# Projection joined with compression, SSM joined with the feed-forward, and the output projection cut in two halves

**Profile.** How to read it: one execution, slowest core, us unless ns; L and a number is a source line. 1 busy time by engine, 2 the same in 40 slices (tenths; PEclk the granted TensorE clock), 3 DMA queues, 4 the chain that set the end, 5 groups by cost and what they waited for, 6 DMA issues and landing times. The chain is left out here.

```text
span 1779.2 us, 29759 instructions
## 1 busy us (share of the span) xinstructions
PE 1611.6 (91%) x11957; PEld 1431.2 (80%) x11958; DVE 1168.8 (66%) x1658; ACT 655.3 (37%) x1071; POOL 879.1 (49%) x641
## 2 busy tenths in 40 slices
PE   7998999789989998878899899999999998889997
PEld 7997999655555554457899889999999997888997
DVE  4895157765444444048132689898999998888876
ACT  6132046545433443212134443333333335433322
POOL 2122100312222111213025588888888889999983
PEclk9999979899999998978989999999999998999998
DMA  7435435123333333561124112222222222344312
GB/s 259 91 120 167 144 148 195 58 66 106 105 120 118 95 95 142 189 191 75 33 55 119 60 48 72 72 81 82 78 73 76 81 76 93 120 144 132 96 48 96
DMA packets 138464, 187.73 MB, mean 106 GB/s; under 512 B 19259, under 2 KB 114019, under 8 KB 136097
## 3 DMA queue, kind: packets, MB, share of 16 engines
q1 hardware_dynamic: 124476, 125.10, 22.6%
q0 software_dynamic: 13200, 60.30, 10.0%
q10 hardware_dynamic: 652, 0.43, 0.1%
HBM read 149.48 MB, written 40.69 MB: 107 GB/s over the span
## 5 line engine op out<-in xcount | busy, mean ns | idle before, releaser
L2772 POOL TENSOR_TENSOR w_rest<-w_raw,w_up 128x1024 fp32r<-128x1024 f32 x88 | 213.2, 2453 | 6.1 <-ACT w_up L2604 4.4
L2467 PE MATMUL ps<-s_up,w_up 128*128 128x258 f32 x704 | 146.6, 290 | 20.8 <-DVE hu L2917 15.5
L2960 DVE SCALAR_TENSOR_TENSOR cv<-hu,ccol,cv 128x1024 f32<-128x1024 f32 x88 | 157.6, 1791 | 1.5 <-ACT cv L2649 0.7
L2765 POOL TENSOR_TENSOR w_raw<-w_raw 128x512 f32<-128x512 f32 x88 | 150.1, 1706 | 13.4 <-DMA w_raw<-in_w_up 8.2
L1577 POOL DMA_INDIRECT unit<-in_cache_kv_sel,rows x64 | 60.5, 946 | 186.7 <-PE ps L1358 97.7
L2563 PE MATMUL ps<-g_up,wd_up 128*128 128x258 f32 x616 | 130.6, 294 | 23.5 <-DVE acc L3018 10.8
L2844 POOL TENSOR_TENSOR wd_rest<-wd_raw,wd_up 128x256 fp32r<-128x256 f32 (+2 forms) x120 | 143.3, 1227 | 4.4 <-ACT wd_up L2679 2.6
L2649 ACT ACTIVATE cv<-hu,ccol 128x1032 f32<-128x1032 f32 x44 | 55.1, 1252 | 241.6 <-DVE hu L2946 241.6
L2467 PE MATMUL ps<-s_rest,w_up 128*128 128x258 f32 x704 | 143.2, 285 | 0.0
L2467 PE MATMUL ps<-s_up,w_rest 128*128 128x258 f32 x704 | 143.1, 285 | 0.0
L1673 DVE TENSOR_REDUCE top<-ps 128x1 f32<-128x384 f32 (+4 forms) x124 | 71.2, 586 | 107.6 <-PE ps L1256 63.2
(11 more groups left out here) (527 smaller groups left out, 4375.5 us busy)
## 6 DMA issues: line engine op xcount, KB each, us to landing
w_raw<-in_w_up SPq DMA_DIRECT2D x44, 512.0 KB, 4.2
g_kept<-cv SPq DMA_DIRECT2D x22, 516.0 KB, 3.1
g_raw<-g_kept SPq DMA_DIRECT2D x22, 516.0 KB, 5.5
wd_raw<-in_w_down SPq DMA_DIRECT2D x88, 128.0 KB, 2.6
unit<-in_cache_kv_win POOLq DMA_DIRECT2D x16, 512.0 KB, 3.8
x_kept<-xT SPq DMA_DIRECT2D x1, 4128.0 KB, 13.2
xT<-x_kept SPq DMA_DIRECT2D x1, 4128.0 KB, 18.4
x_kept_again<-added_row SPq DMA_DIRECT2D x8, 516.0 KB, 3.1
```

The costliest lines, as they stand in the source:

```text
L2467: mm = pe.matmul(k.ps[:, bank + c, 0:HQ], ws[f % 2][:, w, a, :], xs[block][:, a, c * HQ:(c + 1) * HQ], start=(block in OPENS and a == 0 an ...
L2765: pool.tensor_tensor(raw(o), raw(a), raw(b), op).then_inc(w_sum, 1)
L2772: pool.tensor_tensor(group(k.w_rest[f % 2], g), group(k.w_raw[f % 2], g), group(k.w_up[f % 2], g).bitcast(F32), ALU.subtract).then_inc(w_s ...
L2960: dve.scalar_tensor_tensor(k.cv[:, z, 0:SEQ], hu[:, z, 1 - n:SEQ + 1 - n], w, k.cv[:, z, 0:SEQ], ALU.mult, ALU.add)
```

**Timings so far.**

| what | value |
|---|---|
| median of three runs | 1779.04 us |
| the profiled execution | 1780.89 us, span 1779.2 us |
| TensorE matmul busy | 1611.6 us (91%) |
| VectorE, ScalarE, GpSimd busy | 1168.8, 655.3, 879.1 us |
| mean granted clock of TensorE | 0.949 of full speed |

**Reference program.**

```python
z = rmsnorm(x) @ w_in                                  # q, three kv groups, gates, u (the SSM's input)
kv_c = cmp_finish(cmp_partials(kvc_rows, w_cmp), ...)  # compression: blocks of 32 rows, prompt and paged cache
o_nsa = nsa_attend(...)                                # 512 columns
y_ssm = ssm_scan(u, ...)                               # 512 columns
x = x + concatenate([o_nsa, ssm_glu(y_ssm)], axis=-1) @ w_out      # 1024 x 1024
x = ffn_block(x, ...)                                  # up, conv(3), SiLU gate, down
```

**Modification.** Programs: the projection's five engine bodies become functions that the compression program calls first, so that no meeting of the engines stands between them; the first gather of cache rows is issued inside the projection, the others once all projections are through; the tiles of gathered rows are three and not two. The turning of attention, the SSM and the feed-forward become one program in the same way.

The output projection: its half for attention's four input blocks is computed in 24 units of 12 matmuls (block d, column group c), which stand at set places among the SSM's instructions on TensorE: ten before the states' output products are through, two after the turning, two after each of the first three GLU blocks, six at the end. ScalarE copies each unit out of PSUM; the partial rows of the first six blocks go to DRAM and come back. The residual is loaded in eight blocks xs, and GpSimd adds the partial rows to them. The projection's second half, 36 matmuls for each d over the GLU's four blocks, stays in its old place, and the splits of the four GLU blocks stand in the GLU.

The diff, cut to its core:

```diff
@@ projection: the bodies of its five engines become functions @@
-    with nc.Block() as block:
-        @block.sync
-        def _(sp):
+    def project_sync(sp):
...
+        low(9)
+        pool.wait_ge(k.rows_known, 1)
+        pool.wait_ge(k.cw_out, 16)
+        for n in range(2):
+            pool.wait_ge(k.kk_out[n], 32)
+        k.early.gather(pool, 1)
+        low(10)
...
@@ -837,26 +845,34 @@
     k.compress_sems = [k.prompt_in, *tile_in, transposed, moved_act, moved_dve, multiplied, shifted, combined, c_link]
     FILLS, LAG = 8, 2
     width = {0: NP_ROWS}
-    nc.clear_and_free_semaphores(k.project_sems)
+    cache_rows = k.dram["cache_kv_cmp"][0].rearrange("n (r s) x h d -> (n r) (s x h d)", s=SUB)
+
+    def gather(pool, j):
+        pool.indirect_dma_start(tiles[(j - 1) % RING][:].rearrange("n s c d -> n (s c d)"), None, cache_rows,
+                                bass.IndirectOffsetOnAxis(ap=k.rows_of[:, j - 1:j], axis=0)
+                                ).then_inc(tile_in[(j - 1) % RING], 16)
+    k.early.gather = gather
     with nc.Block() as block:
+        @block.sync
+        def _(sp):
+            k.early.sync(sp)
+
         @block.gpsimd
         def _(pool):
-            pool.wait_ge(k.rows_known, 1)
-            rows = k.dram["cache_kv_cmp"][0].rearrange("n (r s) x h d -> (n r) (s x h d)", s=SUB)
-            for b in range(NB):
-                j = b + 1
-                if j >= 3:
-
-                    pool.wait_ge(transposed, FILLS * (j - 1))
-                pool.indirect_dma_start(k.tile[:, j % 2].rearrange("n s c d -> n (s c d)"), None, rows,
-                                        bass.IndirectOffsetOnAxis(ap=k.rows_of[:, b:b + 1], axis=0)
-                                        ).then_inc(tile_in[j % 2], 16)
+            k.early.gpsimd(pool)
+            pool.wait_ge(k.early.projected, k.early.jobs)
+            for j in range(2, NB + 1):
+                if j > RING:
+                    pool.wait_ge(transposed, FILLS * (j - RING + 1))
+                gather(pool, j)
 
         @block.tensor
         def _(pe):
+            k.early.tensor(pe)
+
             def turn(j, f, n):
                 x, quad = f // 4, f % 4
-                tile = k.tile[:, j % 2] if j else k.tile0
+                tile = tiles[(j - 1) % RING] if j else k.tile0
                 for a in range(4):
                     mm = pe.transpose(k.ps[:, f % 4, a * P:a * P + n],
                                       tile[0:n, 4 * quad + a, 2 * x:2 * x + 2, :].rearrange("n h d -> n (h d)"),
...
@@ -877,8 +893,9 @@
                 if j <= NB:
                     if F == 0:
                         pe.wait_ge(k.prompt_in, 5 * 16)
+                        pe.wait_ge(k.early.taken, k.early.takes - 1)
                     elif f == 0:
-                        pe.wait_ge(tile_in[j % 2], 16 * ((j + 1) // 2))
+                        pe.wait_ge(tile_in[(j - 1) % RING], 16 * ((j - 1) // RING + 1))
                     if F >= 4:
 
                         pe.wait_ge(moved_act, F - 3)
@@ -887,6 +904,8 @@
                 if F >= LAG:
                     M = F - LAG
                     j, f = divmod(M, FILLS)
+                    if M == 0:
+                        pe.wait_ge(k.early.taken, k.early.takes)
                     if f == 0 and j >= 2:
 
                         pe.wait_ge(combined, j - 1)
@@ -913,6 +932,8 @@
 
         @block.scalar
         def _(act):
+            k.early.scalar(act)
+
             def shift(j, n):
                 act.wait_ge(multiplied, FILLS * (j + 1))
                 if j >= 2:
...
-def stage_turn_attention(nc, k):
...
@@ recurrent layer: functions that the feed-forward program calls @@
+    FIRST, LATER_PAIRS, LAST_HALVES = 10, 3, 6
+
+    def half_bank(u):
+        if u < FIRST:
+            return 4 + u % 4
+        return (3, 7)[u % 2] if u >= FIRST + 2 else 6 + u % 2
...
+        for d in range(KD):
+            if d + 2 < KD:
+                sp.wait_ge(half_done, 3 * (d + 1))
+                load_wf(d + 2)
+            if d < 6:
+                sp.wait_ge(part_kept, 3 * (d + 1))
+                if d:
+                    sp.wait_ge(part_out, 16 * d)
+                sp.dma_start(partials[d], k.partial[:, d % 2]).then_inc(part_out, 16)
+            if d == 3:
+                sp.wait_ge(tz_done, 1)
+                sp.wait_ge(y_ready, 4)
+                for x in range(4):
+                    load_x(x)
+                sp.wait_ge(h_made, 2)
+                for n in range(2):
+                    sp.dma_start(k.wo_raw[:, n], w_out_rows[:, 4:8, n * P:n * P + P]).then_inc(k.wo_in[n], 16)
+                sp.wait_ge(ends_taken, 1)
+            if 3 <= d < 7:
+                load_partial(d - 3)
+        sp.wait_ge(half_done, 3 * KD)
+        for d in range(4, KD):
+            load_x(d)
+        for d in range(4, 6):
+            load_partial(d)
+
+    def ssm_tensor(pe):
+        for i in range(NT):
+            for a in range(4):
+                mm = pe.transpose(k.ps[:, i, a * P:a * P + P], k.oacc[:, i, a * P:a * P + P], k.ident[:])
+            mm.then_inc(t_turned, 1)
...
+        def halves_of(first, last):
+            for u in range(first, last):
+                d, c = divmod(u, 3)
+                if u == 0:
+                    pe.wait_ge(att_split, 4)
+                if c == 0:
+                    pe.wait_ge(wf_upper, d + 1)
+                    pe.wait_ge(wf_split, d + 1)
+                if 4 <= u < FIRST:
+                    pe.wait_ge(part_kept, u - 3)
+                if u > FIRST + 2:
+                    pe.wait_ge(part_kept, u - 1)
+                bank = half_bank(u)
+                for a in range(4):
+                    for m, (w, x) in enumerate(((k.wf_up, k.att_up), (k.wf_up, k.mix_rest), (k.wf_rest, k.att_up))):
+                        mm = pe.matmul(k.ps[:, bank, 0:TG], w[:, d % 2, a, :], x[:, a, c * TG:c * TG + TG],
+                                       start=(a == 0 and m == 0), stop=(a == 3 and m == 2))
+                mm.then_inc(half_done, 1)
+        pe.wait_ge(s_read, 1)
+        halves_of(0, 3)
+        pe.wait_ge(s_read, 2)
...
+        halves_of(3, 5)
...
+        halves_of(5, 7)
...
+        halves_of(7, 8)
...
+        halves_of(8, FIRST)
...
+        halves_of(FIRST, FIRST + 2)
...
+            if b < LATER_PAIRS:
+                halves_of(FIRST + 2 + 2 * b, FIRST + 4 + 2 * b)
+        halves_of(3 * KD - LAST_HALVES, 3 * KD)
...
+        def add_partial(d):
+            pool.wait_ge(xs_in[d], 16)
+            if d < 6:
+                pool.wait_ge(part_in, 16 * (d + 1))
+            else:
+                pool.wait_ge(part_kept, 3 * (d + 1))
+            pool.tensor_tensor(k.xs[d][:], k.xs[d][:], k.part_back[:] if d < 6 else k.partial[:, d % 2], ALU.add).then_inc(k.xs_ready, 1)
...
+        for d in range(5, KD):
+            wf_low(d)
+            add_partial(d - 5)
+        for d in range(2):
+            pool.wait_ge(k.wo_upper, d + 1)
+            pool.tensor_tensor(k.wo_rest[:, d], k.wo_raw[:, d], k.wo_up[:, d].bitcast(F32), ALU.subtract).then_inc(k.wo_split, 1)
+        add_partial(3)
+        for d in range(4, KD):
...
+    def ssm_vector(dve):
+        link = Link(dve, st_link)
+        for i in range(1, NT, 2):
+            dve.wait_ge(t_turned, i + 1)
+            dve.tensor_copy(k.mixT[:, 0:4, i * P:i * P + P], k.ps[:, i, :].rearrange("p (a q) -> p a q", a=4)).then_inc(t_kept_dve, 1)
+        dve.tensor_copy(k.mixT[:, 0:4, SEQ:TOK], k.osT[:]).then_inc(t_kept_dve, 1)
+        for a in range(4):
+            dve.wait_ge(att_upper, a + 1)
+            dve.tensor_tensor(k.mix_rest[:, a], k.mixT[:, a], k.att_up[:, a].bitcast(F32), ALU.subtract).then_inc(att_split, 1)
...
@@ -2340,8 +2519,10 @@
     with nc.Block() as block:
         @block.sync
         def _(sp):
+            k.front.sync(sp)
+
             def load_wo(d):
-                sp.dma_start(k.wo_raw[:, d % 2], w_out[:, :, d * P:d * P + P]).then_inc(wo_in[d % 2], 16)
+                sp.dma_start(k.wo_raw[:, d % 2], w_out[:, 4:8, d * P:d * P + P]).then_inc(wo_in[d % 2], 16)
 
             def load_up(f, z):
                 sp.dma_start(k.w_raw[f % 2][:, 2 * z:2 * z + 2].rearrange("p b a c -> p (b a) c"),
@@ -2361,8 +2542,7 @@
                 sp.wait_ge(multiplied, f + 1)
...
@@ -2432,21 +2612,25 @@
 
         @block.tensor
         def _(pe):
+            k.front.tensor(pe)
             for d in range(KD):
                 pe.wait_ge(wo_upper, d + 1)
                 pe.wait_ge(wo_split, d + 1)
-                if d >= 2:
+                if d < 2:
+                    pe.wait_ge((k.glu_out, k.sigm)[d], 4)
+                else:
                     pe.wait_ge(o_added, d - 1)
-                for a in range(KD):
+                for a in range(4, KD):
                     if d == 0:
-                        pe.wait_ge(m_split, a + 1)
+                        pe.wait_ge(k.m_split, a - 3)
```

(128 more changed lines are left out.)

1543 lines of the change are left out of this document (754 added, 789 removed).

**Forecast.** TensorE was taken to bound the touched stretches, except at engine meetings and during VectorE's SSM chain. SSM to feed-forward: 82 us instead of 112, 30 less, 5 off for slips; with the first joint about 27 us: 1752 us, range 1737 to 1767.

**Effect.** Change in run time: +0.74%.

The changed kernel took 1790.49 us (median of six runs, 1786.90 to 1793.90) against 1777.82 us before (six runs beside it, 1771.89 to 1779.94): a ratio of 1.0074, with a 95% interval of 1.006 to 1.0089. It is slower by 12.7 us; a gain of 27 us was forecast.

What follows compares the result with a forecast made beforehand.

Steps and rivals of the forecast that it cites:

- The first joint: Between projection and compression: TensorE's 2.98 us standstill shrinks little, as VectorE's last q rows take 2.47 us; gain 1 to 2 us.
- the clock behind it: Behind the joint of projection and compression: the slow clock of 0.54 stays, as the short products of 66 columns stay.
- I expect the GLU to begin when it did.: From SSM to GLU: ten added units and an earlier start of VectorE's chain roughly cancel on TensorE, leaving the GLU's start unchanged.
- ten units of 18 us: Under VectorE's SSM chain: ten units, 18 us, stand where TensorE was said to have idle time.
- a start of that chain that is 8 us earlier: VectorE's SSM chain: starts on half the input products without a meeting of the engines, an estimated 8 us earlier.
- The later units: After the GLU begins: the other fourteen units lengthen what follows by 14 x 1.84 = 26 us.
- The second half: Output projection's remaining half: 44 us of matmuls, plus 12 us of waiting at the third block for GpSimd's sums of partial rows.
- the stop where engines met between the gate and the output projection: Split of the mixed rows between programs: its 5 us of idle TensorE and clock of 0.73 are gone.
- The sentence on the other side: Second half: GpSimd's eight sums and DRAM trips hold every block, units delay the GLU; 1785 us, chance of slower 0.03.

**Why the prediction was wrong.**

The main cause of the outcome is that the change put work on TensorE where TensorE had no idle time for it, and made TensorE wait for queues that run in order. Half of the output projection, the half over attention's channels, became 24 units of 12 matmuls among the SSM's and its gate's instructions. The queues made the loss: with the order of the loads and of GpSimd's work mended and all work kept, the kernel took 1776.91 us, where the changed kernel took 1790.49 us, and the kernel before 1779.58 us beside the one and 1777.82 us beside the other. The loss of 12.7 us became a gain of 2.7 us, and the stage between attention and the up-projection took 254.8 us and not 267.8 us. The units in front of the gate (the GLU) took most of the forecast gain of 27 us: even with the queues mended the gate begins 19.9 us later than before the change, counted from the first product of the turning of attention's output, where the forecast had it begin when it did.

The first joint, of projection and compression, 1 to 2 us. The mechanism was read rightly: TensorE still waits there for VectorE's last q rows (2.9 us where it was 2.98 us), and the clock behind it stays low (0.64 of full speed, 0.54 before). With projection and compression as two programs again, and nothing else undone, the kernel took 1788.3 us. The joint's worth is below what these times resolve (0.3 to 1.6 us by the traces of all kernels), and it has no part in the loss.

"I expect the GLU to begin when it did." This is the step that failed first. It set ten units of 18 us against TensorE's idle time under VectorE's chain of the SSM and a start of that chain that is 8 us earlier. Counted from the first turning product, the gate begins after 94.2 us, before after 70.0 us. In the 36.9 us of the chain (785.9 to 822.8 us) TensorE was busy for 28.79 us in the kernel before, so that it had 8.1 us of idle time and not 18 us:

```profile
785.90:822.80 36.90, 28.79 (x460) 25.76 (x460) 36.47 (x15) 2.50 (x5) 4.32 (x2) 0.72 0.66 197
```

The ten units took 27.0 us, as some 50 of their 120 matmuls ran at the lower of the clock's two levels (0.287 us from matmul to matmul, 0.157 us at the higher). The chain did begin 8.6 us earlier (777.40 and 786.02 us), but 4.2 us of that had been won ahead of the turning. TensorE's idle time on the way to the gate did not shrink (16.9 us before, 16.7 us after), and its busy time grew by 24.4 us. VectorE then waited 27.70 us for TensorE where it had waited 2.76 us.

What runs took apart of the 24.2 us: one 256 KB weight load behind a 2 MB one cost 4.4 us of idle TensorE (the gate came after 88.2 us with it ahead). The matmuls of the ten units cost 8.5 us once that load was early (with 11 of each unit's 12 left out as well, the gate came after 79.7 us). The 9.7 us left were not taken apart by a run, but that last kernel's trace names them. The chain ends 54.8 us after the first turning product and not 57.9 us. From its end to the first turned rows it takes 11.5 us where it took 5.0 us: input products of 4.3 us, whose banks of PSUM the first units now use, and 2.1 us more of the states' products come behind the chain and not under it. And from there to the gate it takes 13.4 us where it took 7.1 us, with the two units that stand between turning and gate (5.0 us in the changed kernel, 849.12 to 854.15 us).

The later units, 26 us for fourteen. This held. From the gate's first product to the last product ahead of the second half, TensorE took 69.7 us in the changed kernel (854.90 to 924.6 us) with twelve units in it, and 47.7 us for the gate alone before (834.91 to 882.6 us): 22.0 us, and 5.0 us for the two units in front of the gate.

The second half (the products over the gate's channels, 36 for each of eight blocks), 44 us of matmuls and 12 us of waiting. From its first product to the last row's sum it took 74.2 us (924.44 to 998.68 us), not 56: 49.7 us of matmuls, 4.9 us of turning the history rows, for which the forecast had no term, and 19.6 us of waiting. The matmuls were sized nearly rightly: a row's sum follows the other after 5.67 us (957.65 and 963.32 us) where nothing holds it, 0.157 us for a matmul where the forecast took 0.153 us; the rest is the lower clock level behind the stops. The waits were mis-sized, and in part in the wrong place. One wait was at the third block, as forecast: 8.45 us there before the history's turning, which only then could begin, and 0.77 us behind it. It came from SyncE's queue, where the load of the history rows stood behind two loads of partial rows for 11.07 us, and not only from GpSimd's sums. The forecast had not looked for the one at the seventh block, 7.78 us, where GpSimd's 6.29 us of feed-forward weight sums come first. Those sums stood there before too, but TensorE then had 72 matmuls of a block to run meanwhile, and waited 2.24 us. With 36 matmuls for a block, GpSimd's work for it is no longer covered. One part of the forecast gain did come: the stop where engines met between the gate and the output projection is gone (9.37 us before; the forecast read 5 us of it).

The sum. The range of 1737 to 1767 us did not hold the time. The gate's delay and the wait at the seventh block together are larger than the whole gain that was forecast. The sentence on the other side named the partial rows and the units, and gave 1785 us; it had every block of the second half held by GpSimd's sums, where the third and the seventh were, and its chance of 0.03 was far too low. The step from "TensorE has idle time there" to "ten units fit there" had no row of TensorE under it.

The Trainium skill bears on two of these steps. "Perfetto Trace Analysis", section "Tensor Engine Instruction (MATMUL, LD_WEIGHTS)", says that ScalarE, VectorE and GpSimd take their instructions strictly first in, first out, while TensorE may draw weight loads forward. This case's traces agree as far as ScalarE goes: it stood for 13.96 us until the weight slice had landed, and the copy of h, behind the slice's copy in its queue, ran only then. "GPSIMD Engine Reference", section 4.1, gives two-input elementwise work on GpSimd about twice VectorE's time. The trace agrees here too: a sum of 128x1032 in float32 takes 2.4 us on GpSimd and 1.23 us on VectorE.

What stays open: the profiled executions of the kernel before and of the changed one differ by 6.0 us (1780.89 and 1786.90 us) and the medians by 12.7 us. The first was 3.1 us slower than its kernel's median and the second 3.6 us faster, so the rest is spread between executions, and no trace shows what it is made of. The part from the up-projection on took 756 us in most profiled executions and 761 us in two of them, in kernels whose change lies ahead of it.

**What to carry to other kernels.**

Before work is moved into an engine's gaps, add up that engine's own timeline between the two events that bound the gap, and compare its idle time there with the work; that a neighbour's chain runs there is no room. When a piece of work is halved, the helpers' work for each piece (weight splits, sums, stores) must be checked against the new, shorter period, since what was hidden before becomes the pace. And read every queue as a list: for each wait at its head, name what stands behind it and who needs that first; clearing one queue can only hand the wait to the next.

**What the runs showed of the hardware.**

A 256 KB load that was issued 0.4 us behind a 2 MB load on the same queue took 9.4 us to land, as long as the large one (9.1 us; in two more kernels 8.9 and 8.8 us, and 8.5 us for the large one); issued 4.8 us ahead of it, it took 3.0 us.

On the way to the gate TensorE was granted 0.74 of full speed before the change and 0.81 with the units, and the products that both kernels have took 53.1 and 45.4 us; with most matmuls of ten units left out it was granted 0.72.

Loading the slice early brought the gate 6.0 us forward, cutting the units short 6.3 us, and both together 14.5 us. Kernels with the same code up to the gate differ by 2 us there; measured from the earliest of them (92.2 us) it is 4.1, 4.3 and 12.5 us. That is no property of the chip, but it shows that the worth of a single repair, measured alone, can be too small: with the units cut short alone, the wait for the late slice grew from 4.43 to 9.60 us.
